# Hybrid encoder trunk: attention computed in pairs of heads on halves of TensorE's array

### What is the reference?

```python
h = rms_norm(x, norm_mix_g)
aq, ak, av, (gla inputs), (mlstm inputs) = split(h @ w_in)
# attention: 8 query heads, 2 key/value heads, head width 64
q = apply_axial_rope(rms_norm(q, qn_g)); k = apply_axial_rope(rms_norm(k, kn_g))
sc = einsum('bqhgd,bkhd->bhgqk', q, k) * 64 ** -0.5
p = softmax(sc)
attn = einsum('bhgqk,bkhd->bqhgd', p, v)
x = x + concat(attn, gla_mixer(...), mlstm_mixer(...)) @ w_out
u = centred_dwconv(rms_norm(x, norm_ffn_g) @ w_up, conv_w, conv_b)
gate, val = split(u)
x = x + (silu(gate) * val) @ w_down
```

### What does the change do?

Two heads that use the two key/value heads make a pair (the columns of the query projection and the rows of the output projection are reordered on the host so that a pair's 128 columns are adjacent). Queries and keys are transposed first, straight from the token layout, and split into high and low parts when they leave PSUM; scores then take three passes for each head, on the rows 0 to 63 or 64 to 127. One reduction serves both heads. The probabilities are scaled by the inverse sum before they are transposed, on VectorE. In the products with the values the values are stationary, 64 columns for each head, and the transposed probabilities move, so that the result comes out with features on the partitions; the gather no longer transposes it. A pair takes two places of the feed-forward part: attention has 34 places behind its transposes, where there were 35.

```diff
...
@@ -66,7 +67,8 @@
-N_ATT = AH * SB
+N_PAIR = AH // KVH
+N_ATT = N_PAIR * SB
@@ -75,7 +77,7 @@
-ATT_PLACES = SB + 1 + N_ATT + 3
+ATT_PLACES = SB + 1 + 2 * N_ATT + 2
...
@@ -321,6 +321,11 @@
+
+        def pair_of(p):
+
+            j, qt = divmod(p, SB)
+            return j, qt, 4 + p % 2 * 2
...
@@ -557,57 +562,57 @@
-                    tt = t - 1
-                    if tt >= 0:
-                        pe.wait_ge(qk_lo, 2 * (n * SB + tt) + 2)
-                        if tt >= 1:
-                            pe.wait_ge(qkT_act, 2 * (n * SB + tt))
-                            pe.wait_ge(qkT_dve, n * SB + tt)
-                        for b in range(3):
-                            for i in range(4):
-                                src = (qd[:, tt % 2, 4 * b + i, :, :] if b < 2 else kd[:, tt % 2, i // 2, i % 2, :, :])
-                                tr = pe.transpose(ps[:, 4 + b, i * P:(i + 1) * P],
-                                                  src.rearrange("p r d -> p (r d)").bitcast(F32), ident[:])
-                            tr.then_inc(qkT_psum, 1)
-                    if t == SB:
-                        gate_inputs(0)
+                    if t < SB:
+                        bank = 4 + t % 2 * 2
+                        pe.wait_ge(rot_ready, n * SB + t + 1)
+                        if t >= 2:
+                            pe.wait_ge(qkT_lo, 2 * (n * SB + t - 1))
+                        for j in range(N_PAIR):
+                            tr = pe.transpose(ps[:, bank, j * P:(j + 1) * P], tokA[:, t, j * P:(j + 1) * P], ident[:])
+                        tr.then_inc(qkT_psum, 1)
+                        if t:
+                            pe.wait_ge(qkT_lo, 2 * (n * SB + t))
+                        pe.transpose(ps[:, 5, 0:P], tokA[:, t, AK:AK + P], ident[:]).then_inc(qkT_psum, 1)
+                    if t >= 2:
+                        gate_inputs(t - 2)
                     yield
                 b0 = n * N_ATT
-                for i in range(N_ATT + 3):
-                    if i < N_ATT:
-                        h, qt = divmod(i, SB)
-                        if i == 0:
-                            pe.wait_ge(qkT_act, 2 * (n + 1) * SB)
-                            pe.wait_ge(qkT_dve, (n + 1) * SB)
-                        if i >= 2:
-                            pe.wait_ge(prob_ready, b0 + i - 1)
-                        q = qs[:, h, qt * P:(qt + 1) * P]
-                        pe.matmul(ps[:, 4 + i % 2, :], q, ks[:, 1, h // 4, :], start=True, stop=False)
-                        pe.matmul(ps[:, 4 + i % 2, :], q, ks[:, 0, h // 4, :], start=False,
-                                  stop=True).then_inc(sc_ready, 1)
-                    if i < 3:
-                        gate_inputs(i + 1)
-                    if i >= 3:
-                        v = i - 3
-                        if v == 0:
+                for i in range(2 * N_ATT + 2):
+                    if i == 0:
+                        gate_inputs(3)
+                    p = i // 2
+                    if i % 2 == 0 and p < N_ATT:
+                        j, qt, bank = pair_of(p)
+                        if p == 0:
+                            pe.wait_ge(qkT_lo, 2 * (n + 1) * SB)
+                        elif p == 1:
                             pe.wait_ge(z_taken, 4 * n + 4)
-                        pe.wait_ge((pT_even, pT_odd)[v % 2], n * N_ATT // 2 + v // 2 + 1)
-                        if v >= 1:
-                            pe.wait_ge(ao_done, b0 + v)
-                        c0 = AV + v // (4 * SB) * HD
+                        else:
+                            pe.wait_ge(ao_done, b0 + p - 1)
+                        for a, b in ((0, 1), (1, 0), (0, 0)):
+                            for g in range(KVH):
+                                rows = slice(g * HD, (g + 1) * HD)
+                                mm = pe.matmul(ps[:, bank + g, :], qs[rows, a, j, qt * P:(qt + 1) * P], ks[rows, b, :],
+                                               start=(a < b), stop=(a == b))
+                        mm.then_inc(sc_ready, 1)
+                    if i % 2 == 0 and i:
+                        j, qt, bank = pair_of(p - 1)
+                        for g in range(KVH):
+                            pe.wait_ge(prob_scaled, KVH * (b0 + p - 1) + g + 1)
+                            for kt in range(SB):
+                                tr = pe.transpose(ps[:, bank + g, kt * P:(kt + 1) * P], prob[:, g, kt * P:(kt + 1) * P],
+                                                  ident[:])
+                            tr.then_inc(pT_psum, 1)
+                    if i % 2 and i > 1:
+                        j, qt, bank = pair_of(p - 1)
+                        pe.wait_ge(pT_act, b0 + p)
+                        pe.wait_ge(pT_dve, b0 + p)
                         for kt in range(SB):
-                            mm = pe.matmul(ps[:, 7, v % 8 * HD:(v % 8 + 1) * HD], pT[:, v % 2, kt, :],
-                                           tokA[:, kt, c0:c0 + HD], start=(kt == 0), stop=(kt == SB - 1))
+                            for g in range(KVH):
+                                rows = slice(g * HD, (g + 1) * HD)
+                                mm = pe.matmul(ps[rows, bank, 0:P], tokA[:, kt, AV + g * HD:AV + (g + 1) * HD],
+                                               pT[:, g, kt, :], start=(kt == 0), stop=(kt == SB - 1))
                         mm.then_inc(ao_psum, 1)
-                    if 2 <= i < N_ATT + 2:
-                        v = i - 2
-                        pe.wait_ge(prob_ready, b0 + v + 1)
-                        if v >= 1:
-                            pe.wait_ge((pT_even, pT_odd)[(v - 1) % 2], n * N_ATT // 2 + (v - 1) // 2 + 1)
-                        for kt in range(SB):
-                            tr = pe.transpose(ps[:, 6, kt * P:(kt + 1) * P], prob[:, v % 2, kt * P:(kt + 1) * P],
-                                              ident[:])
-                        tr.then_inc(pT_psum, 1)
@@ -772,14 +777,10 @@
-                    for b in range(2):
-                        if tt >= 2:
-                            pe.wait_ge(mixl_ready, 3 * (n * SB + tt - 2) + 1 + 2 * b)
-                        for i in range(4):
-                            src = (tokA[:, tt, i * P:(i + 1) * P] if b == 0 else
-                                   (gg, co)[i // 2][:, tt, i % 2 * P:(i % 2 + 1) * P])
-                            tr = pe.transpose(ps[:, 4 + tt % 2 * 2 + b, i * P:(i + 1) * P], src, ident[:])
-                        tr.then_inc(mix_psum, 1)
+                    for i in range(4):
+                        tr = pe.transpose(ps[:, 4 + tt, i * P:(i + 1) * P],
+                                          (gg, co)[i // 2][:, tt, i % 2 * P:(i % 2 + 1) * P], ident[:])
+                    tr.then_inc(mix_psum, 1)
...
@@ -1055,34 +1056,29 @@
-                        if t >= 2:
-                            act.wait_ge(qkT_psum, 3 * (n * SB + t - 1))
-                        act.activation(qd[:, t % 2, :, 0, :], tokA[:, t, 0:AH * HD].rearrange("p (h d) -> p h d", h=AH),
-                                       ACT.Copy).then_inc(qk_hi, 1)
-                        act.activation(kd[:, t % 2, 0, :, :, :],
-                                       tokA[:, t, AK:AV].rearrange("p (g d) -> p g d", g=KVH).unsqueeze(2)
-                                       .to_broadcast([P, KVH, 2, HD]), ACT.Copy).then_inc(qk_hi, 1)
-                    if t >= 1:
-                        u = t - 1
-                        tok = slice(u * P, (u + 1) * P)
-                        for b, dst in ((0, qs[:, 0:4, tok]), (2, ks[:, :, :, tok].rearrange("p r g t -> p (r g) t"))):
-                            act.wait_ge(qkT_psum, 3 * (n * SB + u) + b + 1)
-                            act.activation(dst, ps[:, 4 + b, :].rearrange("p (h t) -> p h t", h=4),
-                                           ACT.Copy).then_inc(qkT_act, 1)
-                    if t == SB:
-                        take_gate(0)
+                        bank = 4 + t % 2 * 2
+                        tok = slice(t * P, (t + 1) * P)
+                        act.wait_ge(qkT_psum, 2 * (n * SB + t) + 1)
+                        act.activation(qs[:, 0, :, tok], ps[:, bank, :].rearrange("p (j t) -> p j t", j=N_PAIR),
+                                       ACT.Copy).then_inc(qkT_hi, 1)
+                        act.wait_ge(qkT_psum, 2 * (n * SB + t) + 2)
+                        act.activation(ks[:, 0, tok], ps[:, 5, 0:P], ACT.Copy).then_inc(qkT_hi, 1)
+                    if t >= 2:
+                        take_gate(t - 2)
                     yield
                 b0 = n * N_ATT
-                for i in range(N_ATT + 3):
-                    if 1 <= i <= N_ATT:
-                        v = i - 1
-                        act.wait_ge(nmx_ready, b0 + v + 1)
-                        if v >= 2:
-                            act.wait_ge(pT_psum, b0 + v - 1)
```

(134 more changed lines are left out.)

### What does the profiler show before the change?

One profiled execution on the slowest core, in us unless ns is written; L12 is line 12 of the kernel. 1 busy time (PEld: TensorE's weight loads), 2 busy tenths in 40 slices (PEclk: granted clock), 3 DMA queues, 4 the chain that ended last, 5 costly groups with the idle time before them and its releaser, 6 DMA issues.

```text
span 2947.4 us, 39998 instructions
## 1 busy us (share of the span) xinstructions
PE 2765.7 (94%) x16208; PEld 2332.7 (79%) x16208; DVE 1697.1 (58%) x2664; ACT 1283.5 (44%) x1941; POOL 943.6 (32%) x392
## 2 busy tenths in 40 slices
PE   6978988899989999999998999999998999899998
PEld 6967877678768788978877888987876888688887
DVE  4556545666766545447667655445776655554544
ACT  3344342466455324256446433326545543333332
POOL 2410213322222443432232344441232334344442
PEclk9989978899999999999999999999998999999999
DMA  4210104211112323221121323231121132232322
GB/s 151 93 47 1 64 29 148 75 39 63 59 62 72 110 97 117 95 68 51 58 68 61 100 93 115 91 104 50 44 72 63 65 108 88 77 121 100 100 93 72
DMA packets 71487, 234.92 MB, mean 80 GB/s; under 512 B 7672, under 2 KB 9848, under 8 KB 71176
## 3 DMA queue, kind: packets, MB, share of 16 engines
q1 hardware_dynamic: 63824, 216.83, 21.6%
q10 hardware_dynamic: 7480, 15.53, 1.7%
HBM read 220.80 MB, written 8.39 MB: 78 GB/s over the span
## 4 chain that ended last, share of the span: by engine, by line
PE 77%; DVE 11%; ACT 7%; issue 3%; DMA 0%; POOL 0%; ACTq 0%; SPq 0%; DVEq 0%
PE ps L393 21%; PE ps L395 20%; PE ps L394 20%; PE ps L599 4%; PE ps L739 3%; PE ps L608 2%; ACT accv L966 1%; PE ps L653 1%; ACT whi L860 1%; PE ps L569 1%; DVE sqsum L1362 1%; PE ps L585 1%; DVE accv L1493 1%; DVE accv L1496 1%; PE ps L586 1%
## 5 line engine op out<-in xcount | busy, mean ns | idle before, releaser
L387 POOL TENSOR_TENSOR wlo<-raw,whi 128x1024 fp32r<-128x1024 f32 x388 | 943.4, 2442 | 1978.1 <-ACT whi L860 1978.1
L393 PE MATMUL ps<-hh,wlo 128*128 128x512 f32 x1952 | 791.2, 405 | 20.8 <-DVE accv L1496 8.4
L395 PE MATMUL ps<-hh,whi 128*128 128x512 f32 x1952 | 772.5, 396 | 0.0
L394 PE MATMUL ps<-hl,whi 128*128 128x512 f32 x1952 | 771.1, 395 | 0.0
L393 PEld LDWEIGHTS ps<-hh,wlo 128*128 128x128 f32 x1952 | 371.4, 190 | 103.4 <-issue 24.1
L860 ACT ACTIVATE whi<-raw 128x1024 fp32r<-128x1024 f32 x388 | 399.0, 1050 | 120.0 <-PE ps L395 84.7
L395 PEld LDWEIGHTS ps<-hh,whi 128*128 128x128 f32 x1952 | 372.3, 191 | 81.5
L394 PEld LDWEIGHTS ps<-hl,whi 128*128 128x128 f32 x1952 | 372.3, 191 | 76.0 <-issue 3.1
L1575 DVE TENSOR_TENSOR x<-x,ps 128x512 f32<-128x512 f32 x352 | 236.8, 685 | 171.0 <-PE ps L395 170.8
L393 PE MATMUL ps<-acth,wlo 128*128 128x512 f32 x704 | 288.7, 410 | 40.3 <-DVE x L1575 24.3
L394 PE MATMUL ps<-actl,whi 128*128 128x512 f32 x704 | 280.8, 399 | 0.0
(11 more groups left out here) (230 smaller groups left out, 3705.4 us busy)
## 6 DMA issues: line engine op xcount, KB each, us to landing
raw<-d_w_ffn SPq DMA_DIRECT2D x264, 512.0 KB, 3.2
raw<-d_w_units SPq DMA_DIRECT2D x124, 512.0 KB, 3.2
d_x_out<-x SPq DMA_DIRECT2D x32, 256.0 KB, 4.2
x<-d_x_in ACTq DMA_DIRECT2D x2, 2048.0 KB, 10.7
x<-d_x_out ACTq DMA_DIRECT2D x2, 2048.0 KB, 10.3
x<-d_x_in SPq DMA_DIRECT2D x8, 256.0 KB, 5.1
x<-d_x_in SPq DMA_DIRECT2D x1, 2048.0 KB, 11.3
mR<-d_sel ACTq DMA_DIRECT2D x4, 400.0 KB
```

What stands on the lines that cost most here:

```text
L387: pool.tensor_tensor(wlo[:, u % SPLIT, :, :], raw[:, u % RAW, :].rearrange("p (k c) -> p k c", k=KT), whi[:, u % SPLIT, :, :].bitcast(F32) ...
L393: pe.matmul(out, stat[1], mov[0], start=first, stop=False)
L394: pe.matmul(out, stat[0], mov[1], start=False, stop=False)
L395: return pe.matmul(out, stat[0], mov[0], start=False, stop=last)
```

### What were the times without the change?

| | |
|---|---|
| time, median of 3 runs | 2963.79 us (2947.03 to 2968.86) |
| the profiled execution's own time | 2949.24 us |
| its span | 2947.4 us |
| TensorE busy (matmul) | 2765.7 us, 94% |
| VectorE busy | 1697.1 us, 58% |
| ScalarE busy | 1283.5 us, 44% |
| GpSimd busy | 943.6 us, 32% |
| TensorE clock granted, mean | 0.966 |
| chain that ended last | TensorE 77%, VectorE 11%, ScalarE 7%, issue 3% |

### What happened to the run time?

The edit saved 0.87% of the run time.

| | before | after |
|---|---|---|
| median time | 2950.42 us | 2931.23 us |
| ratio, with its 95% interval | | 0.9913 (0.989 to 0.9937) |
| span of the profiled execution | 2947.4 us | 2928.6 us |
| TensorE busy | 2765.7 us | 2715.0 us |
| TensorE clock, mean | 0.966 | 0.960 |

The change made the kernel 0.9% faster, by nine executions of each kernel. Executions of one kernel differ (2946 to 2969 us before), so gains are told by the ratios, and a single profiled span only shows where time went. TensorE's busy time fell by 50.7 us, the span by 18.8: some 32 us of what was taken off TensorE came back as time in which it sits idle.

The account below looks back on a forecast made before the run. The prediction took TensorE to bound the kernel where the change acts. It summed 2964 - 72 + 12 + 10, rounded down a little for the clock, to 2908 us, between 2858 and 2955.

Parts of the forecast that it names:

- the likeliest case: Whole kernel: faster by over 1%, chance 0.74; within 1% had 0.16 and slower by over 1% had 0.10.
- Less work on TensorE, about 1 us a pair: Attention beside feed-forward parts: overlapping halves cut scores 0.90 to 0.69 us, values 1.68 to 0.9; 48 us over 48 pairs.
- Fewer query, key and mix transposes, 20 to 25 us, and some 8 in the first part: Fewer transposes and a shorter start of each attention part save 20 to 25 us; first part's transposes save some 8.
- The loop of about 6 us a pair: First attention part: scores wait for the output two pairs before, 6 us a pair against 4.57, adding about 20 us.
- 10 us of stalls beside the feed-forward parts: Attention beside feed-forward parts: the loop adds perhaps 10 us of stalls, where two places last about 6.5 us.

### Why was the prediction right and where it was not?

The forecast was 2908 us, between 2858 and 2955, 56 us less than the 2964 known for the kernel before, with faster by over 1% as the likeliest case; measured were 2931.23 us against 2950.42 and 0.9% (0.63 to 1.1), so the range held and the likeliest case did not come. Direction and mechanism were right: halves that run over one another, less work on TensorE, a new loop that takes some back. The gain was 19 us by the medians and 26 by the ratio, and most of it came from something that the forecast did not have: that the time fell into the range is in part luck.

**Main cause.** Beside the feed-forward parts TensorE's saving came back as waiting: the scores of a pair wait for the output of two pairs before, which VectorE copies out of PSUM only behind the scaling of the pair between. From the first score to the sixteenth addition of the down projection, a stretch with the same feed-forward work in both kernels, the three runs take 131.6, 133.1 and 130.5 us after the change, where they took 127.2 to 127.4, though 2.6 us of products for linear attention's gates now stand ahead of it. Attention's own matmuls fell by 6.5 to 7.4 us there, TensorE's waits rose from 3.1 to 12.3, and the feed-forward matmuls between take 4.0 to 5.5 us more, with 0.09 us more at each start of a group on halves and a granted clock of 0.95 to 0.97 in place of 0.99. With that one copy moved ahead of the scaling, nothing else changed, the kernel took 0.9811 of the time before (0.9764 to 0.9858) in place of 0.9913, about 30 us less; the waits for the copy fell from 8.4 to 1.4 us in a stretch, and the same stretches took 122.5 to 125.3 us. What gain the change itself shows is largely one of place: attention is one place shorter, so linear attention falls beside other pieces of the feed-forward part. With an empty place put back the ratio was 0.997 (0.9944 to 0.9995), and each run beside a feed-forward part took as long as before the change.

**Less work on TensorE, about 1 us a pair.** Mis-sized: 0.54 us. The scores were to fall from 0.90 to 0.69 us and stayed at 0.89; the values fell from 1.68 to 1.02 us, not to 0.9; the transposes, said to stay as they are, rose from 0.72 to 0.85. With both heads on the same half the scores took 1.59 us and the values 1.89, so the overlap is there, at 1.8 and not 2. For the scores it only makes up for three passes in place of two. Over 48 pairs the term was 26 us and not 48. The Trainium skill, in "TensorEngine Tiling (Array Packing)", section Key Properties, says that tiles work independently and that a change of the tiling mode drains TensorE; the trace agrees with the first by those 1.59 and 1.89 us. It agrees with the second as far as it goes: the matmul after a change of shape starts 0.32 us behind the one before, where 0.23 is the rule. With two such starts behind feed-forward matmuls a pair, the saving is nearer 0.36 us a pair, 17 us in all.

**Fewer query, key and mix transposes, 20 to 25 us, and some 8 in the first part.** Right in size for queries and keys: the first scores come 5.3 us sooner after the start of each of the three feed-forward parts (16.9 us in place of 22.2, third run), 16 us, and 6.8 us sooner in the first part. The mix part, the transposes that the gather makes, went the other way: lined up by VectorE's additions of the down projection, each gather beside a feed-forward part lost 2 to 3 us, though TensorE transposes half as much there.

**The loop of about 6 us a pair.** The loop was named rightly: scores, maximum, exponentials, scaling, the copy of the output, the next scores. It takes 5.08 us at the full clock and 6.78 in stretches where the granted clock was at its lower level. From first to last score the first part grew from 75.7 to 91.1 us, 15 against a forecast of 20. The clock belongs to this: 0.76 over the first part after (169 to 288 us), 0.87 before (169 to 285). Fifteen steps at the full clock would be 76.2 us after (5.08 each) and 68.6 before (4.57), so by this estimate half of the 15 us is the longer loop and half is time at the lower clock. Why the clock fell is not shown: TensorE was busy 72% of the part after the change and 83% before, but with the copy moved it was busy 71% and had 0.88, and with the empty place, which leaves these steps as they were, 0.67.

**10 us of stalls beside the feed-forward parts.** The step that failed. It was argued that two places, put at 6.5 us, are longer than the loop of 6, so that little would show. Two places last longer than that, 7.9 us a pair of heads before, but the overlap was wrong: ScalarE's feed-forward work stands between the steps of the loop. Four of the five waits in a stretch come where ScalarE does a Silu between the maximum and the exponential, with a table load of 1.28 us on either side, so that the exponential starts 3.2 us late and the scaling and the copy with it; one loop then takes 8.3 us. It showed in every run: 8.4 us for the copy and 3.5 at the first pair, against 3.1 for the same steps before, 26 us over three runs. That moving the copy takes the waits away was run; ScalarE's part in them is read from the traces alone.

**What was left out.** The shift by one place, worth about 20 us of spans. Added up from the spans of the two profiled executions, lined up step by step: up to the first feed-forward part that has attention beside it 1 us more; then, over three runs, 16 less up to the first scores, 13 more in the stretch of the scores, 7 less in the rest of attention, 19 less in linear attention and the start of mLSTM (the shift), 9 more behind that, nearly all in the gathers: 19 us less, the 18.8 that the spans show. The shares of the gathers are read from traces alone; no run isolated them.

### What carries over to other kernels?

When work comes off the engine that bounds a kernel, follow the buffer that it writes next: if the copy that frees it stands in another engine's program behind a step of the next item, the saved time turns into a wait, and moving that one instruction can be worth as much as the whole rewrite (here about 30 us, with a wide interval, against 26 by the same ratios). Ask what every engine in the loop does between its steps, table loads of ScalarE included. In a kernel of interleaved places, a change that alters the number of places also moves everything behind it; put the place back before the gain is credited to the change (here the ratio went from 0.9913 to 0.997). Count passes before halves: two heads' scores side by side in three passes cost what they cost one after the other in two (0.89 against 0.90 us).

### What did the runs show of the hardware?

A VectorE subtraction of two SBUF operands takes longer while GpSimd works. VectorE's and GpSimd's timeline in the gather after the change, where both operands are in SBUF:

```profile
947.48 0.69 DVE L1862 TENSOR_TENSOR hl<-tokA,hh 128x512 fp32r<-128x512 f32 x1 [1.22 <-ACT hh L1246]
949.88 2.40 POOL L392 TENSOR_TENSOR wlo<-raw,whi 128x1024 fp32r<-128x1024 f32 x1 [6.27 <-ACT whi L861]
950.35 2.48 DVE L1862 TENSOR_TENSOR hl<-tokA,hh 128x512 fp32r<-128x512 f32 x1 [0.66 <-ACT hh L1246]
```

and before, where one operand came from PSUM:

```profile
957.65 2.40 POOL L387 TENSOR_TENSOR wlo<-raw,whi 128x1024 fp32r<-128x1024 f32 x1 [5.54 <-ACT whi L860]
958.09 0.69 DVE L1871 TENSOR_TENSOR hl<-ps,hh 128x512 fp32r<-128x512 f32 x1 [0.63 <-ACT hh L1253]
```

The same subtraction takes 0.69 us alone and 2.0 to 2.48 beside GpSimd; with a PSUM operand 0.69 in both cases. The scaling of the probabilities, from SBUF to SBUF, takes 0.48 us alone and 1.40 on the mean in the 12 of 128 cases beside GpSimd. The Trainium skill says in "GPSIMD Engine Reference", section Specifications, that GpSimd's SBUF interfaces are shared with VectorE, with contention for instructions with two SBUF inputs; the rows of the subtraction agree. It fits the loss in the gathers, which no run tried by itself.
